# GLU products that read their tokens in phase order in a hybrid decoder block

### Which function is being tuned?

```python
h = rms_norm(x, g_pre_mix[l])
z = h @ w_in[l]
q, k, v, glu_in, z_ga, z_gc = jnp.split(z, ...)
# inside conformer_conv_mixer
h = glu_in + b_glu
u, gate = jnp.split(h, 2, axis=-1)
u = u * jax.nn.sigmoid(gate)
u = lax.conv_general_dilated(u, w_dw..., feature_group_count=CONV_CHANNELS) + b_dw
```

### What does the change do?

The moving operand of the GLU products is now read in phase order: eight runs of 64 tokens, each with a step of 8 elements (16 bytes). PSUM is written in order, so PSUM and sg hold the tokens in phase order already, and VectorE's last step reads both in order. The values and the number of instructions stay.

```diff
             for which in range(2):
-                ins = self.mm(e, self.bank[n % 2 * 2 + which][:, 0:w],
+                a0 = 128 - HALO if tt < 0 else 128 + tt * 512
+                ins = self.mm(e, self.bank[n % 2 * 2 + which][:, 0:w].rearrange("p (f i) -> p f i", f=NPH),
                               [(self.wg[c % 3][:, which, kc * 128:(kc + 1) * 128],
-                                self.hT_own[:, kc, 128 - HALO if tt < 0 else 128 + tt * 512:128 + (tt + 1) * 512])
+                                self.hT_own[:, kc, a0:a0 + w].rearrange("p (i f) -> p f i", f=NPH))
                                for kc in range(KC)])
...
         def glu(c, tt):
             n = self.slot_of[(c, tt)]
             w = HALO if tt < 0 else 512
-            phases = lambda a: a[:, 0:w].rearrange("p (i f) -> p f i", f=NPH)
+            phases = lambda a: a[:, 0:w].rearrange("p (f i) -> p f i", f=NPH)
```

### What did one profiled run look like?

One profiled execution on the slowest core, in us unless ns is written; L12 is line 12 of the kernel. 1 busy time (PEld: TensorE's weight loads), 2 busy tenths in 40 slices (PEclk: granted clock), 3 DMA queues, 4 the chain that ended last, 5 costly groups with the idle time before them and its releaser, 6 DMA issues.

```text
span 1457.9 us, 26236 instructions; the slowest of 8 cores (1450.9 to 1457.9 us)
## 1 busy us (share of the span) xinstructions
PE 1344.8 (92%) x9152; PEld 723.1 (50%) x9152; DVE 688.2 (47%) x970; ACT 559.5 (38%) x1081; POOL 390.6 (27%) x490
## 2 busy tenths in 40 slices
PE   2978998999999999999599999889999999999997
PEld 1444554665665755765244444344444444444443
DVE  3768991365566566467444444663121333121122
ACT  3634332366676576575411111442111232111111
POOL 3749972144154165140000000322110110000000
PEclk9999999999999999999699999999999999999999
DMA  9485633122324215113915010905864212444111
GB/s 239 148 208 169 133 114 86 23 63 63 60 56 87 64 38 116 23 59 91 241 36 87 16 29 2 259 1 99 154 109 81 64 44 68 78 72 75 27 58 58
DMA packets 50832, 127.52 MB, mean 87 GB/s; under 512 B 7168, under 2 KB 24592, under 8 KB 50320
## 3 DMA queue, kind: packets, MB, share of 16 engines
q0 software_dynamic: 15456, 56.14, 22.6%
q1 hardware_dynamic: 33808, 64.45, 14.4%
q10 hardware_dynamic: 1440, 5.24, 1.1%
HBM read 155.06 MB, written 22.63 MB: 122 GB/s over the span
## 4 chain that ended last, share of the span: by engine, by line
PE 73%; issue 3%; DMA 3%; ACT 2%; DVE 2%; POOL 0%; DVEq 0%; SPq 0%; ACTq 0%; POOLq 0%
PE ps L332 58%; PE ps L1566 10%; DMA sT<-sn_d 3%; PE ps L1045 2%; PE ps L1023 2%; DVE tmp L1214 1%; ACT P L1115 1%; PE ps L1472 0%; ACT lnd L1133 0%; DVE t L1431 0%; DVE xs L1464 0%; DVE acc L1181 0%; ACT junk L1416 0%; ACT rb L1138 0%; ACT qT L1085 0%
## 5 line engine op out<-in xcount | busy, mean ns | idle before, releaser
L332 PE MATMUL ps<-h2T,wf 128*128 128x512 bf16 x1408 | 304.2, 379 | 1.9 <-ACT h2T L1479 1.9
L332 PEld LDWEIGHTS ps<-h2T,wf 128*128 128x128 bf16 x1408 | 137.7, 98 | 167.9 <-issue 2.0
L332 PE MATMUL ps<-hT_own,wq 128*128 128x512 bf16 x768 | 184.0, 389 | 7.2 <-PEq L278 4.0
L1605 DVE TENSOR_TENSOR aT<-sgf,ps 128x512 bf16<-128x512 f32 x88 | 60.5, 687 | 236.4 <-PE ps L332 236.4
L1566 PE MATMUL ps<-wf,aT 128*128 128x512 bf16 x704 | 153.4, 379 | 0.0
L1214 DVE SCALAR_TENSOR_TENSOR tmp<-ps,bias 128x256 f32<-128x256 f32 (+3 forms) x296 | 134.4, 494 | 40.3 <-PE ps L1023 29.4
L1579 ACT ACTIVATE sgf<-ps 128x512 f32<-128x512 f32 x88 | 52.5, 597 | 246.6 <-PE ps L332 246.6
L1115 ACT ACTIVATE P<-tmp 128x256 bf16<-128x256 f32 (+2 forms) x256 | 107.2, 465 | 82.5 <-DVE tmp L1214 79.4
L332 PE MATMUL ps<-hT_own,wglu 128*128 128x512 bf16 (+1 forms) x640 | 121.0, 343 | 3.1 <-DVE uT L740 3.1
L332 PE MATMUL ps<-hT_own,wgt 128*128 128x512 bf16 x512 | 118.1, 385 | 0.0
L332 PEld LDWEIGHTS ps<-hT_own,wq 128*128 128x128 bf16 x768 | 70.4, 99 | 95.1 <-issue 21.5
(11 more groups left out here) (132 smaller groups left out, 1789.5 us busy)
## 6 DMA issues: line engine op xcount, KB each, us to landing
wf<-w_f POOLq DMA_DIRECT2D x55, 512.0 KB, 5.6
wq<-w_qkv POOLq DMA_DIRECT2D x12, 768.0 KB, 9.4
xin<-x_own SPq DMA_DIRECT2D x16, 512.0 KB, 12.9
x<-x_own SPq DMA_DIRECT2D x16, 512.0 KB, 23.0
y<-x SPq DMA_DIRECT2D x16, 512.0 KB, 2.6
bias<-bias SPq DMA_DIRECT2D x12, 512.0 KB, 8.7
xin<-x_halo ACTq DMA_DIRECT2D x10, 512.0 KB, 5.7
u_d<-uT SPq DMA_DIRECT2D x8, 520.0 KB, 6.9
```

What stands on the lines that cost most here:

```text
L332: ins = e.matmul(out, l, r, start=(start and i == 0), stop=(stop and i == len(pairs) - 1))
L1605: e.tensor_tensor(out=self.aT[:, j, qq * 512:(qq + 1) * 512], in0=self.sgf[n % 2][:, :], in1=self.bank[self.p6_pair(n) + 1][:, :], op=ALU. ...
```

### How long did it take before?

| what | value |
|---|---|
| time, median of 3 | 1457.62 us (1457.24 to 1459.83) |
| time of the profiled execution | 1459.48 us |
| its span (slowest core) | 1457.9 us |
| spans of the 8 cores | 1450.9 to 1457.9 us |
| TensorE busy | 1344.8 us, 92% |
| VectorE, ScalarE busy | 688.2 us, 559.5 us |
| from 130 to 170 us: TensorE, VectorE busy | 36.40 us, 37.30 us |
| from 170 to 210 us: TensorE, VectorE busy | 38.51 us, 38.94 us |
| mean of one 128-column V product | 222 ns |

### What was expected?

TensorE was taken to set the pace from about 38 to 210 us. Slower reads adding 16 us, less 3 us of VectorE's relief, gave 13 us, taken as 12 (1470 us); the prediction was 1468 us, range 1451 to 1486 us.

### Did it help?

Change in run time: +23.6%.

The changed kernel takes 1803.68 us in the median, the kernel before 1458.41 us in the same comparison: a ratio of 1.2364 (95% interval 1.2344 to 1.2383), 345 us slower.

A forecast was written before the change was run, and what follows sets the result against it.

The forecast's parts named there:

- TensorE sets the pace where the change acts: From about 38 to 210 us TensorE bounds the kernel, one GLU product about every 0.216 us; VectorE is the near second.
- VectorE's relief: GLU's last step reading in order, 0.69 instead of 1.14 us, frees 14 us of VectorE over 32 steps; 3 us of gain.
- The read at 16 bytes: GLU products' moving operand at about 0.48 ns an element instead of 0.42: 31 ns a product, 16 us over 512.
- A much slower read at two cycles an element: Moving operand of the GLU products read at two cycles an element, adding about 100 us; chance a tenth.
- The strongest way to the other side: A 16-byte stride costs the GLU products' moving operand nothing, so only VectorE's relief is left: 1454 us.

### Why was the prediction wrong?

The forecast was 1468 us, in a range of 1451 to 1486 us; measured were 1803.68 us.

**The main cause of the outcome.** The change makes all 512 full GLU products read a moving operand of which each element lies in 16 bytes of its own, and such a product is issued every 0.90 us instead of every 0.216 us, on the engine that sets the pace. 512 x 0.684 us is 350 us; the kernel became 345 us slower, all of it before the attention units begin (581.54 us instead of 236.31 us). With nothing changed but the order of that read, and VectorE's last step to match, the cost follows the number of 16-byte stretches that a product touches:

| moving operand of 512 columns | stretches of 16 bytes | a product every | us of the kernel |
|---|---|---|---|
| in order (before) | 64 | 0.216 us | 1458 |
| step 2 elements | 128 | 0.225 us | 1463 |
| step 4 elements | 256 | 0.45 us | 1553 |
| pairs, 8 elements apart (tokens in another order) | 256 | 0.45 us | 1554 |
| step 8 elements (the change) | 512 | 0.90 us | 1804 |
| step 16 elements | 512 | 0.92 us | 1807 |

From 128 stretches on, that is 1.76 ns for each, whatever is read from it; read in order, 64 x 1.76 = 113 ns would stay under the 216 ns that a product of 512 columns takes anyway. Pairs and the step of 4 agree to the digit (16 products in 7.39 us) though their steps differ, so the count of stretches, not the length of a step, is what is paid for. The pattern's form isn't the cause either: the step of 2 has the same two dimensions and costs 9 ns. In all these runs the operand begins at a multiple of 16 bytes of its tile; another start wasn't tried.

**TensorE sets the pace where the change acts.** Right. With VectorE's last GLU step alone made as fast as in the change (1.14 us to 0.75 us, tokens in the wrong order), the kernel took 1455.46 us instead of 1460.2 us: 5 us for 12.5 us of VectorE's work.

**VectorE's relief: 14 us of its time, 3 us of the kernel's.** The mechanism was right, the sizes were near: 12.5 us of its time, and 5 us of the kernel's (ratio 0.9967, interval 0.9955 to 0.9978). The step in order takes 0.75 us and not 0.69 us; the row that was taken for it is another operation, a product of two tensors without the bias.

**The read at 16 bytes costs 31 ns a product, 16 us in all.** This is the step that failed: measured were 684 ns a product, 350 us in all. It took the price of a strided read from the V products of the attention units, whose weights are read at a step of 32 bytes, 0.062 us for 128 elements, 0.48 ns each, and laid it on the moving operand. Measured were 1.76 ns an element for the moving operand at a step of 16 bytes, and 1.79 ns at 32 bytes, at least 3.7 times the price of the weights at that step. The 0.48 ns is at most their price, since the 128 columns of the product take nearly that long when nothing is strided. And where the weights at a step of 8 bytes cost next to nothing (128-column products every 0.056 us, 0.44 ns a column), the moving operand at 8 bytes needs 0.45 us instead of 0.216 us. Here the weight load at a stride said nothing of the moving operand at the same stride.

**A much slower read at two cycles an element, some 100 us more, had a tenth of a chance.** The side was right, yet even this stopped short: 0.90 us for 512 columns are 4.2 cycles of 2.4 GHz a column. The range ended at 1486 us, since no row priced a moving operand with a step and the nearest one was taken for a bound. It wasn't one.

**The strongest way to the other side** had the stride free on the moving side, 1454 us. It failed too: of the steps that were tried, only that of 4 bytes is nearly free, at 0.225 us. The Trainium skill, page "SBUF — State Buffer", section "Specifications (TRN2)", states lines of 16 bytes, two hits per line for full bandwidth, and a penalty for each crossing to a new line. The runs agree with the 16 bytes and the crossing: 0.90 us with one element to a line. They differ on the two hits: with two elements to a line the product still took 0.45 us, twice the 0.216 us in order, and only with four 0.225 us. The measurement decides.

**What the prediction left out: the clock.** While the slow products run, the granted clock falls to 0.50, its 1.2 GHz level. That doesn't touch them: from 290 to 294 us the grant is 1.00 and from 296 to 298 us 0.50, and the weight loads stand 0.90 us apart in both. It slows the work between them: the convolution products and the transposes together are busy about 20 us longer. The waits that vanish pay that back. Before, from 38 to 210 us (us in total, times, longest):

```profile
PE ps L530 <- DVE hT_halo L728: 7.4, 5, 3.8
PE ps L332 <- ACT cst L645: 6.9, 2, 3.6
PE ps L332 <- DVE uT L740: 3.1, 3, 2.1
...
```

After, from 40 to 560 us:

```profile
PE ps L332 <- DVE uT L741: 1.1, 1, 1.1
```

From the start to the first attention product, the whole first stage reads so (length; busy us and instructions of PE and the others; granted clock; DMA share; GB/s), before and after:

```profile
0.00:236.31 236.31, 181.47 (x1272) 107.04 (x1273) 168.68 (x180) 102.32 (x188) 158.93 (x189) 0.98 0.61 163
...
0.00:581.54 581.54, 551.38 (x1272) 141.26 (x1273) 146.87 (x180) 102.55 (x188) 147.13 (x189) 0.74 0.24 66
```

TensorE is busy 369.9 us longer and idle 24.7 us less (54.8 us before, 30.2 us after), which gives the 345 us. Of the busy time, some 350 us are the full products and about 20 us the work that the lower clock slows; the narrow halo products (8.8 us instead of 4.4 us) are in neither. The parts add up to a few us more than the whole, since records of neighbouring groups overlap. With the step of 4 elements, where the clock stays up, the shorter idle time shows by itself: 512 x 0.235 us are 120 us, yet TensorE is busy only 115 us longer and idle 22 us less, and the kernel lost 93 us.

### What carries over to other kernels?

Count how many 16-byte stretches of SBUF a moving operand touches: at 1.76 ns each, up to 128 for 512 columns are all but free here, and 512 make the product four times as long. If a later engine needs another order and TensorE sets the pace, let that engine pick it up, even if its step takes half as long again (1.14 us instead of 0.75 us here); sorting the data where it is first written is another way, not tried here. Neither the read of a product (0.90 us) nor its write to PSUM (0.42 us, against 0.216 us) sorts into 8 phases for nothing. Before a change to an operand's pattern, look for a row with that same operand in that pattern; where there is none, leave the range wide on the bad side.

### What did the runs show that was not expected?

- Weights and moving operand have different prices for the same step: at most 0.48 ns and 1.79 ns an element at 32 bytes.
- A product limited by its read takes 0.90 us at a granted clock of 1.00 and of 0.50.
- The granted clock falls while slow products run although TensorE's records cover the whole time (busy 100 of 100 us from 200 to 300 us, granted clock 0.66). With products every 0.45 us it stays up (0.99 from 40 to 300 us).
- The granted clock of the changed kernel's windows reads 1.00 up to 220 us, yet transposes at 214.17 us take 1.03 us for eight, as they do at 0.50 (304.37 us); at a granted clock of 1.00 with the step of 4 they take 0.63 us. The kernel before shows the same at its start: 8 transposes at 11.62 us take 1.01 us while the grant reads 1.00. That the clock was really low there is an inference from these durations.
- VectorE's step over PSUM and gate takes 751 ns in order and at 8 bytes, 1125 ns at 16 bytes and 1136 ns at 32 bytes.
- Products that write PSUM 256 bytes apart are issued every 0.42 us, two cycles of 2.4 GHz a column.
